# A float32 decoder trunk: the first weight piece taken by k tile, and two norms taken by column halves with their scale applied to the results

**Trace summary.** One profiled execution on the slowest core, in us unless ns is written; L12 is line 12 of the kernel. 1 busy time (PEld: TensorE's weight loads), 2 busy tenths in 40 slices (PEclk: granted clock), 3 DMA queues, 4 the chain that ended last, 5 costly groups with the idle time before them and its releaser, 6 DMA issues.

```text
span 1349.6 us, 17717 instructions
## 1 busy us (share of the span) xinstructions
PE 1304.4 (97%) x6582; PEld 1047.9 (78%) x6586; DVE 1059.4 (78%) x929; ACT 850.9 (63%) x740; POOL 6.5 (0%) x43
## 2 busy tenths in 40 slices
PE   6999999998999999999999999999999999999996
PEld 5989999987877888667888866788876678887664
DVE  5775454456867997889988788998878899987886
ACT  5343333343637676778776677777767787666774
POOL 0000000000000000000000000000000000000000
PEclk9999999999998999999999999999999999999999
DMA  9745555554039998999999899999989999998991
GB/s 327 231 162 176 187 187 187 188 187 153 20 120 394 393 367 315 377 393 394 394 394 393 314 392 394 395 394 394 375 313 395 395 393 394 394 387 314 393 394 54
DMA packets 194222, 419.18 MB, mean 311 GB/s; under 512 B 8544, under 2 KB 40800, under 8 KB 194144
## 3 DMA queue, kind: packets, MB, share of 16 engines
q1 hardware_dynamic: 193136, 415.83, 83.7%
q10 hardware_dynamic: 1008, 2.24, 0.5%
HBM read 416.99 MB, written 1.05 MB: 310 GB/s over the span
## 4 chain that ended last, share of the span: by engine, by line
PE 91%; DVE 6%; issue 2%; ACT 1%; DMA 0%; DVEq 0%; ACTq 0%
PE bank L1361 56%; PE bank L1666 20%; PE bank L1683 6%; DVE low L998 2%; PE bank L1739 2%; PE bank L1697 1%; PE bank L1658 1%; DVE low L826 1%; PE bank L1535 1%; PE bank L1370 1%; PE bank L1745 1%; PE bank L1642 1%; PE bank L1746 1%; PE bank L1556 0%; DVE newton L846 0%
## 5 line engine op out<-in xcount | busy, mean ns | idle before, releaser
L998 DVE TENSOR_TENSOR low<-ring,w_hi 128x2048 fp32r<-128x2048 f32 x312 | 702.3, 2287 | 75.3 <-ACT w_hi L630 74.2
L630 ACT CAST w_hi<-ring 128x2048 fp32r<-128x2048 f32 x312 | 586.5, 1910 | 108.9 <-PE bank L1361 95.0
L1361 PE MATMUL bank<-w_hi,gT_hi 128*128 128x512 f32 x448 | 179.2, 400 | 0.0
L1361 PE MATMUL bank<-low,gT_hi 128*128 128x512 f32 x448 | 176.7, 394 | 0.0
L1361 PE MATMUL bank<-w_hi,gT_lo 128*128 128x512 f32 x448 | 176.6, 394 | 0.0
L1361 PE MATMUL bank<-xT_hi,w_hi 128*128 128x256 f32 (+1 forms) x512 | 143.1, 280 | 0.0
L1361 PE MATMUL bank<-xT_hi,low 128*128 128x256 f32 (+1 forms) x512 | 143.0, 279 | 0.0
L1361 PE MATMUL bank<-xT_lo,w_hi 128*128 128x256 f32 (+1 forms) x512 | 142.9, 279 | 0.0
L826 DVE TENSOR_TENSOR low<-ring,w_hi 128x2048 fp32r<-128x2048 f32 x56 | 126.3, 2287 | 20.3 <-ACT w_hi L546 20.2
L1666 PE MATMUL bank<-w_hi,gT_hi 128*128 128x512 f32 x352 | 141.0, 401 | 0.0
L1666 PE MATMUL bank<-low,gT_hi 128*128 128x512 f32 x352 | 138.7, 394 | 0.0
(11 more groups left out here) (248 smaller groups left out, 1708.5 us busy)
## 6 DMA issues: line engine op xcount, KB each, us to landing
ring<-in_od_exp_wg SPq DMA_DIRECT2D x112, 1024.0 KB, 10.4
ring<-in_od_exp_wu SPq DMA_DIRECT2D x112, 1024.0 KB, 11.2
ring<-in_od_exp_wd SPq DMA_DIRECT2D x112, 1024.0 KB, 11.2
ring<-in_ev_ffn_wg SPq DMA_DIRECT2D x11, 1024.0 KB, 5.2
ring<-in_ev_ffn_wu SPq DMA_DIRECT2D x11, 1024.0 KB, 5.1
ring<-in_ev_ffn_wd SPq DMA_DIRECT2D x11, 1024.0 KB, 4.8
ring<-in_ev_w_in SPq DMA_DIRECT2D x10, 1024.0 KB, 10.4
ring<-in_od_w_qkv SPq DMA_DIRECT2D x5, 1024.0 KB, 5.1
```

Source lines behind the costliest of these rows:

```text
L630: nc.scalar.copy(w_hi[:, (FRONT + i) % SPLITS, :], ring[q % RING][:]).then_inc(hi_ready, 1)
L998: nc.vector.tensor_tensor(low[q % RING][:], ring[q % RING][:], w_hi[:, (FRONT + i) % SPLITS, :].bitcast(F32), ALU.subtract).then_inc(lo_re ...
L1361: ins = mm(dst, fixed, moving, start=start and i == 0, stop=stop and i == 2)
```

**Timings so far.**

| what | value |
|---|---|
| median of 3 runs | 1353.22 us (1349.2 to 1353.62) |
| profiled execution, its own time | 1351.32 us |
| its span | 1349.6 us |
| PE busy | 1304.4 us, 97% of the span |
| DVE busy / ACT busy | 1059.4 us / 850.9 us |
| stretch 15.1 to 95.0 us (mixer) | PE busy 79.90 of 79.90 us |
| stretch 95.0 to 110.0 us (norm 1) | PE busy 14.17 of 15.00 us |
| stretch 310.0 to 336.0 us (rest of the attention's projections) | PE busy 25.74 of 26.00 us |
| stretch 425.0 to 1349.6 us (experts) | PE busy 904.32 of 924.60 us, DMA share 0.98 |
| chain that ended last | PE 91%, DVE 6%, issue 2%, ACT 1% |

**Task.**

```python
def rms_norm(x, g):
    xf = x.astype(jnp.float32)
    y = xf * lax.rsqrt(jnp.mean(xf * xf, axis=-1, keepdims=True) + EPS)
    return (y * g.astype(jnp.float32)).astype(x.dtype)

def swiglu(x, wg, wu, wd):
    return (jax.nn.silu(x @ wg) * (x @ wu)) @ wd
...
    z = xn @ w_in                       # first product of the even mixer, 1024 -> 2560
...
    qkv = xn @ w_qkv + b_qkv            # first product of the attention, 1024 -> 1280
...
    for layer in range(DEPTH):          # DEPTH = 2, x is (1, 256, 1024) float32
        i = layer // 2
        if layer % 2 == 0:
            h = h + conv_gmlp_mixer(rms_norm(h, ev_norm1_g[i]), ev_w_in[i], ...)
            h = h + swiglu(rms_norm(h, ev_norm2_g[i]), ev_ffn_wg[i], ev_ffn_wu[i], ev_ffn_wd[i])
        else:
            h = h + swa_sink_attention(rms_norm(h, od_norm1_g[i]), positions, od_w_qkv[i], ...)
            h = h + moe_swiglu(rms_norm(h, od_norm2_g[i]), od_router_w[i], ...)
    return rms_norm(h, final_norm_g)
```

**Change tried.** The first weight piece (piece V0: four k tiles of 512 columns) is read by four DMAs of one k tile each, and each k tile is cast, subtracted and multiplied by itself. Norm 0 still goes by token tile, but its transposed halves are split one at a time between these parts.

Norms 1 and 2 go by column halves: for both token tiles, half 0 of h is completed, multiplied by the gain alone, transposed and split, and then half 1. The reciprocal root is computed once for both tiles, at the end, and isn't applied to the normed input but to what the products give. After norm 1 TensorE spreads the root over the partitions (a product of ones with a diagonal matrix), the gate product is multiplied by it ahead of Silu (a new VectorE operation for each of the 11 units of the FFN, into the new buffer f_g), and the value product's root is applied where the FFN's output is added to h. After norm 2 the root is applied in the operation that adds the bias of the attention's projections. The last products ahead of both norms, and the first behind them, are ordered by column half or k half instead of by token tile. In the attention's projections the first two pieces change places.

The diff, cut:

```diff
 EARLY = 3
-SQUARES = 3 * TT + 4
+SQUARES_3 = TT + 2 * 2 * TT
+SQUARES = SQUARES_3 + 2 * TT
 EP = 6 * EU
...
@@ -342,12 +349,16 @@
                     return rows(ev_ffn_wu[0], 0, KT, 256 * u, 256), KT
                 if p == d:
                     return rows(ev_ffn_wd[0], 2 * u, 2, 0, D), 2
-        if p == QKV0:
+        if p == QKV0 + 1:
             return rows(od_w_qkv[0], 0, KT, NQ * HD, 2 * NKV * HD), KT
         if p < WO0:
-            c, k = divmod(p - QKV0 - 1, 2)
+            c, k = ((0, 0), None, (0, 1), (1, 0), (1, 1))[p - QKV0]
             return rows(od_w_qkv[0], 4 * k, 4, N * c, N), 4
         return rows(od_w_o[0], 2 * (p - WO0), 2, 0, D), 2
...
             if p == WOUT0:
                 load_gain(sp, 1)
                 sp.dma_start(router[:], od_router_w[0].rearrange("(k p) e -> p k e", p=P)).then_inc(ld_router, 16)
+            if p == V0:
+                for k in range(4):
+                    sp.dma_start(v_part(ring_a[V0], k), rows(ev_w_in[0], k, 1, 3 * CONV + GM, GM)).then_inc(
+                        landed_v[k] if k < 3 else landed[V0], 16)
+                continue
...
+        def square_part(n, half, a):
+            i = 2 * half + a
+            act.wait_ge(h_added, 4 * (n - 1) + i + 1)
+            act.wait_ge(sq_ready, TT + 4 * (n - 1) + i)
+            nc.scalar.activation(f_g[:].rearrange("p c t -> p (c t)"), h[:, a, N * half:N * half + N], ACT.Square,
+                                 accum_out=ssq_half[:, a, half:half + 1]).then_inc(sq_ready, 1)
+        def turned_hi_half(n, half):
+            for a in range(TT):
+                act.wait_ge(norm_t, 4 * n + 2 * half + a + 1)
+                nc.scalar.copy(xT_hi[:, 4 * half:4 * half + 4, P * a:P * a + P],
+                               bank[HALF_BANKS[half][a]][:].rearrange("p (k t) -> p k t", k=4)).then_inc(xT_hi_ready, 1)
...
         def norm(n, p0):
-            norm_square(n, 0)
-            if n:
-                split_hi(p0)
-            turned_hi(4 * n, 0, NORM_BANKS)
-            split_hi(p0 + 1)
-            norm_square(n, 1)
-            turned_hi(4 * n, 1, NORM_BANKS)
-            split_hi(p0 + 2)
-        norm_square(0, 0)
-        turned_hi(0, 0, NORM_BANKS)
-        split_hi(V0)
-        norm_square(0, 1)
+            for half in range(2):
+                for a in range(TT):
+                    square_part(n, half, a)
+                if half == 0:
+                    split_hi(p0 + 2)
+                turned_hi_half(n, half)
+        def v_hi(k):
+            act.wait_ge(landed_v[k] if k < 3 else landed[V0], 16)
+            nc.scalar.copy(hi(V0, 4)[:, k:k + 1, :], v_part(ring_a[V0], k)).then_inc(v_hi_ready if k < 3 else hi_ready, 1)
+        norm_square(0)
+        for k in range(2):
+            v_hi(k)
+        turned_hi(0, 0, NORM_BANKS, (0,))
+        for k in range(2, 4):
+            v_hi(k)
+        at[0] = V0 + 1
+        norm_square(1)
+        turned_hi(0, 0, NORM_BANKS, (1,))
         split_hi(V0 + 1)
         turned_hi(0, 1, NORM_BANKS)
         split_hi(V0 + 1 + 2)
...
@@ -613,14 +651,13 @@
         for u in range(FU):
             g, up, d = ffn_pieces(u)
             split_hi(up + 2)
-            act.wait_ge(piece_used, g + 1)
-            b = bank[(0, 4)[u % 2]]
-            nc.scalar.activation(f_s[:], b[:].rearrange("p (c t) -> p c t", c=2), ACT.Silu).then_inc(silu_ready, 1)
+            act.wait_ge(g_scaled, u + 1)
+            nc.scalar.activation(f_s[:], f_g[:], ACT.Silu).then_inc(silu_ready, 1)
             act.wait_ge(act_ready, u + 1)
             if u >= 2:
                 act.wait_ge(piece_used, ffn_pieces(u - 2)[2] + 1)
             nc.scalar.copy(fT_hi[:, u % 2], f_a[:]).then_inc(fT_hi_ready, 1)
...
-        def norm_scale(n, a):
-            dve.wait_ge(sq_ready, TT * n + a + 1)
+        def norm_scale(a):
+            dve.wait_ge(sq_ready, a + 1)
             then(nc.vector.tensor_scalar(neg_var[:, a:a + 1], ssq[:, a:a + 1], -1.0 / D, -EPS, ALU.mult, ALU.add))
             rsqrt((a,))
-            dve.wait_ge(ld_gain[n % 2], 16 * (n // 2 + 1))
+            dve.wait_ge(ld_gain[0], 16)
             for half in range(2):
                 c = slice(N * half, N * half + N)
                 nc.vector.scalar_tensor_tensor(out=xn[:, a, c], in0=h[:, a, c], scalar=rstd[:, a:a + 1],
-                                               in1=gain[n % 2][:, c], op0=ALU.mult, op1=ALU.mult).then_inc(xn_ready, 1)
-        def turned_lo(first, a, banks):
-            for i in range(2):
+                                               in1=gain[0][:, c], op0=ALU.mult, op1=ALU.mult).then_inc(xn_ready, 1)
+        def turned_lo(first, a, banks, parts=(0, 1)):
+            for i in parts:
                 dve.wait_ge(xT_hi_ready, first + 2 * a + i + 1)
                 c = slice(P * a, P * a + P)
                 nc.vector.tensor_tensor(xT_lo[:, 4 * i:4 * i + 4, c], bank[banks[2 * a + i]][:].rearrange("p (k t) -> p k t", k=4),
                                         xT_hi[:, 4 * i:4 * i + 4, c].bitcast(F32), ALU.subtract).then_inc(xT_lo_ready, 1)
-        def norm(n, last, p0):
-            add_to_h(n - 1, last, ACC, 0)
-            norm_scale(n, 0)
-            split_lo(p0)
-            turned_lo(4 * n, 0, NORM_BANKS)
-            add_to_h(n - 1, last, ACC, 1)
+        def turned_lo_half(n, half):
+            for a in range(TT):
+                dve.wait_ge(xT_hi_ready, 4 * n + 2 * half + a + 1)
+                k, c = slice(4 * half, 4 * half + 4), slice(P * a, P * a + P)
+                nc.vector.tensor_tensor(xT_lo[:, k, c], bank[HALF_BANKS[half][a]][:].rearrange("p (k t) -> p k t", k=4),
+                                        xT_hi[:, k, c].bitcast(F32), ALU.subtract).then_inc(xT_lo_ready, 1)
+        def add_to_h(n, half, a, last, scale=None):
+            i = 2 * half + a
+            if i == 3:
+                dve.wait_ge(piece_used, last + 1)
+            else:
+                dve.wait_ge(acc_done, 3 * (n - 1) + i + 1)
+            c, acc = slice(N * half, N * half + N), bank[ACC[2 * a + half]]
+            if scale is None:
+                nc.vector.tensor_tensor(h[:, a, c], h[:, a, c], acc[:], ALU.add).then_inc(h_added, 1)
+            else:
+                nc.vector.scalar_tensor_tensor(out=h[:, a, c], in0=acc[:], scalar=scale[:, a:a + 1], in1=h[:, a, c],
+                                               op0=ALU.mult, op1=ALU.add).then_inc(h_added, 1)
+            dve.wait_ge(h_added, 4 * (n - 1) + i + 1)
+            nc.vector.tensor_tensor(xn[:, a, c], h[:, a, c], gain[n % 2][:, c], ALU.mult).then_inc(xn_ready, 1)
+        def norm(n, last, p0, scale=None):
+            dve.wait_ge(ld_gain[n % 2], 16 * (n // 2 + 1))
+            for a in range(TT):
+                add_to_h(n, 0, a, last, scale)
             split_lo(p0 + 1)
-            norm_scale(n, 1)
-            turned_lo(4 * n, 1, NORM_BANKS)
-            split_lo(p0 + 2)
-        def add_to_h(n, last, banks, a):
-            for half in range(2):
-                if (a, half) == (1, 1):
-                    dve.wait_ge(piece_used, last + 1)
-                else:
-                    dve.wait_ge(acc_done, 3 * n + 2 * a + half + 1)
-                hs = h[:, a, N * half:N * half + N]
-                nc.vector.tensor_tensor(hs, hs, bank[banks[2 * a + half]][:], ALU.add).then_inc(h_added, 1)
+            turned_lo_half(n, 0)
+            for a in range(TT):
+                add_to_h(n, 1, a, last, scale)
+            turned_lo_half(n, 1)
+            dve.wait_ge(sq_ready, TT + 4 * n)
+            then(nc.vector.tensor_tensor(ssq[:], ssq_half[:, :, 0], ssq_half[:, :, 1], ALU.add))
+            then(nc.vector.tensor_scalar(neg_var[:], ssq[:], -1.0 / D, -EPS, ALU.mult, ALU.add))
+            rsqrt((0, 1))
...
+        def v_lo(k):
+            if k < 3:
+                dve.wait_ge(v_hi_ready, k + 1)
+            else:
+                dve.wait_ge(hi_ready, V0 + 1)
+            nc.vector.tensor_tensor(v_part(low_a[V0], k), v_part(ring_a[V0], k), hi(V0, 4)[:, k:k + 1, :].bitcast(F32),
+                                    ALU.subtract).then_inc(v_lo_ready if k < 3 else lo_ready, 1)
+        norm_scale(0)
+        v_lo(0)
+        turned_lo(0, 0, NORM_BANKS, (0,))
+        for k in range(1, 4):
+            v_lo(k)
+        at[0] = V0 + 1
+        norm_scale(1)
+        turned_lo(0, 0, NORM_BANKS, (1,))
+        turned_lo(0, 1, NORM_BANKS, (0,))
         split_lo(V0 + 1)
-        turned_lo(0, 1, NORM_BANKS)
+        turned_lo(0, 1, NORM_BANKS, (1,))
         split_lo(U0)
         dve.wait_ge(spw_t, 1)
         nc.vector.tensor_copy(sp_wT[:], bank[4][:].rearrange("p (h i) -> p h i", h=GH)).then_inc(spw_ready, 1)
...
         norm(1, FFN0 - 1, FFN0)
+        for a in range(TT):
+            nc.vector.tensor_scalar(diag[:, a, :], ident[:], rstd[:, a:a + 1], None, ALU.mult).then_inc(diag_ready, 1)
         for u in range(FU):
             g, up, d = ffn_pieces(u)
+            split_lo(up + 1)
+            if u == 0:
```

(178 more changed lines are left out.)

31 lines of the change are left out of this document (16 added, 15 removed).

**Predicted.** TensorE was taken to set the pace, with only its idle gaps to win. Start 1.5, norm 1 0.4 and norm 2 5.5 us sum to 7.4 us, giving 1346 us, range 1341 to 1351 us.

**Effect.** The kernel now needs 1.2% less time.

| | us |
|---|---|
| before, median of 4 runs | 1351.21 (1348.97 to 1353.62) |
| after, median of 4 runs | 1334.48 (1333.16 to 1335.81) |
| ratio after to before | 0.9876, 95% interval 0.9851 to 0.9901 |
| profiled execution after, its own time / its span | 1333.16 / 1331.4 |
| PE busy, before and after | 1304.4 and 1292.8 |

The two profiled executions differ by 18.2 us in their spans, the medians by 16.7 us.

A forecast was written before the change was run, and what follows sets the result against it.

The forecast's parts named there:

- the stretch behind norm 1: At norm 1: most of 0.8 us of idle time goes, less about half a microsecond for the spreading product; 0.4 us won.
- only those gaps can be won: Mixer and FFN: TensorE is busy except where a norm or the first weight piece isn't ready; only that idle time is winnable.
- Start: First weight piece by k tile: first product near 10.8 us, the other 36 from near 18 us, ending 1.5 us earlier.
- Norm 2: At norm 2, the largest term: 4.7 us idle and 1.5 us slow clock, 0.5 us idle remaining; 5.5 us go.
- The eleven new VectorE operations cost nothing: In the FFN units: about 0.7 us each, 7.7 us together, hidden by several microseconds of slack per unit's result.
- The experts keep the gain: Behind the FFN: attention and experts start earlier, with their loads, and keep the gain; no loss was counted.

**Why the prediction fell short: right in direction, half in size.**

**The main cause of the 16.7 us: 96 fewer products in the first FFN unit, about 10 us, which the forecast did not have.** It held that where the change acts only TensorE's idle gaps can be won, read the stretch behind norm 1 by its idle time (0.8 us) and gave it 0.4 us; 11.0 us were gained there. In that stretch TensorE had been busy with 192 products of 128 tokens each, one every 0.112 us; by column halves it makes 96 of 256 tokens, one every 0.117 us. With the halves kept and only the products cut back to 128 tokens the kernel took 1344.5 us, against 1334.5 us with the full change (ratios to the kernel before 0.9958 and 0.9876), and the unit grew in the trace from 11.3 to 21.3 us, by 10.0 us. The step that failed is "only those gaps can be won": it took a busy TensorE for a TensorE that does needed work.

The Trainium skill, TensorE: Matmul & The Clock Gate, section "Back-to-back issue gap", says that the spacing of products in a real stream is set by the weight load and the product together, and that the formula for a product by itself under-counts at small widths; it gives about 81 ns at 128 columns. The trace agrees that the product by itself doesn't set the spacing at 128 columns, but its spacing there was 112 ns. At 512 columns the page gives about 131 ns and the trace has 234 ns for these float32r products; for this kernel the trace decides.

**Full width wasn't free to have before.** In the old order, with the unit at full width, TensorE waited 6.2 and 1.4 us for the second tile's norm and then ran its transposes and first products at about half speed: 1349.6 us against 1349.9 us for the kernel before in the same comparison (ratio 0.9991, 0.9977 to 1.0006). So the 96 products saved, about 10 us, were paid back in waits and slow products. The narrow products had been the price of overlapping the norm. The halves along the contraction (the model width that a product sums over) remove the price, since each half feeds full-width products over all tokens.

**Start: forecast 1.5 us, 3.1 us by the two traces.** The mechanism was right: by k tile the first 12 products began at 10.95 us instead of 15.09 us. The size was off because the other 36, which wait for the second tile's norm, were expected from near 18 us on and partly at half speed; they began at 17.52 us and took 8.67 us, 0.24 us each, against 8.41 us before. The start varies by itself: norm 1's first transposes began at 96.1 to 97.4 us in four traces with the old start and at 92.9 to 94.2 us in four with the new one, and the means differ by 3.1 us. With this part alone in the old kernel the stretch ended 2.7 us earlier, while the whole time, 1347.2 us against 1349.9 us (ratio 0.9966 to 1.0015), did not settle it.

**Norm 2: forecast 5.5 us, 6.7 us by the two traces** (7.6 us in the stretch behind the FFN, less 0.87 us of transposes that had moved ahead of it). The forecast took 4.7 us of idle time and 1.5 us of slow clock less 0.5 us of idle time to remain, which makes 5.7 and not 5.5 us. Nearly all idle time went: 0.24 us is left of 4.9. The mechanism was right. Whether the size was off is open: with the old norm 2 the stretch from its first transposes to those of the attention took 36.9 and 37.1 us in two traces (the last 8 transposes 1.97 us) and 35.8 us in two others (1.32 us), so against the latter the gain is about 5.5 us. With only the root left out of the normed input and the tiles kept, the kernel took 1347.4 us against 1349.9 us (ratio 0.9979, 0.9965 to 0.9993) and 2.5 us stayed idle; so the late root gives about half of this gain, and the rest is left for the order by halves.

**"The eleven new VectorE operations cost nothing": right as far as the trace goes.** They scale the gate product ahead of Silu in each unit of the FFN. From FFN unit 1 to the FFN's last product the kernel took 174.3 us before and 175.3 us after, the difference being mostly one set of transposes of 0.87 us, and in the FFN's stretch after the change TensorE was busy for 177.57 of 177.57 us. Leaving them out was not tried.

**"The experts keep the gain": wrong.** The forecast let the gain of the stages ahead pass through the experts whole. At the second expert the kernel was 22.3 us ahead in the traces, at the end 18.2 us. (1.7 of the 22.3 us come from the stretch ahead of the experts, which differs by 1.9 us between two traces with the whole change.) The change puts 19 more instructions ahead of the expert loop in ScalarE's program, and at this place ScalarE stops for 4 us at each of the loop's two returns; TensorE then waits for it, and a loop pass takes 232.50 us where an undisturbed one takes 231.1. With 33 more instructions that wait for nothing, and the whole change kept, the pauses were gone and the kernel took 1330.5 us instead of 1334.5 us; with 19 such instructions in the old kernel they appeared and it took 1355.1 us against 1351.2 us (ratio 1.0023, 1.0012 to 1.0035). Two pauses account for about 2.8 of the 4.1 us lost. The rest is the granted clock in the middle of a loop pass, where TensorE waits 2.0 us for VectorE. It stayed at 1.00 behind that wait in some passes and fell to 0.76 to 0.79 over 5 us in others, which are 1.6 us longer (232.7 instead of 231.1 us, with TensorE busy for 230.6 instead of 229.1 us). Both kinds occur in kernels with and without the change, so this isn't put down to it; two of the three passes before were free of it, and one of the three after.

The Trainium skill, Runtime: NRT & Kernel Launch, section "Instruction fetch mechanics", says that an engine's program is fetched in blocks of 256 instructions, two of which are held, and that a taken branch to a target outside them has to wait for a fetch. What the two moved kernels did fits that rule: at 278 recorded instructions the loop is longer than one block, and ten more instruction packets came with the pauses. No run here shows the blocks' borders themselves.

**What to carry to other kernels.**

Read a busy TensorE twice: the spacing of its products by shape tells whether a narrow product is cheaper than a wide one, and a split that overlaps a norm may double the products' cost, as it did here at 128 against 256 tokens. If work must be halved to overlap something, halve it along the contraction and leave the moving side at full width; and where a scale per row commutes with the products, apply it to results, off the path. After any edit ahead of a hardware loop, look for "issue" time at the loop's return and compare the packets of the instruction queue.

**What the runs showed of the hardware that was not expected.**

- Float32r products with 128 moving columns followed one another every 0.112 us, with 256 columns every 0.117 us, and with 512 every 0.234 us, all at a granted clock of 1.00 (2.4 GHz). The cost is nearly flat from 128 to 256 columns.
- A loop of the same instructions cost ScalarE 0 or 4.0 to 4.6 us at its return, by its place in the program alone: 20 or 21 packets in the instruction queue without the pauses, 30 or 31 with them.
- TensorE's return from a wait: after 6.2 us without work, at half the spacing of its transposes (1.94 us for 8 instead of 0.87 us) and with products 0.21 us apart instead of 0.12 us, at a granted clock of 0.50, that is 1.2 GHz instead of 2.4 GHz. After the same wait of 2.0 us in equal passes of one loop the clock either stayed at 1.00 or dropped, which cost 0 or about 1.6 us.
